# Two transformer blocks in fp32: the second normalization's token factor and shift taken out of the MLP's input

**Trace summary.** The page is one execution under the profiler, slowest core; times in us unless marked ns, Lnnn a source line. Parts: engine busy times, 40 slices in busy tenths (PEclk is TensorE's granted clock), DMA queues, the critical chain, the costliest instruction groups (busy, mean ns, idle before and its releaser), DMA issues.

```text
span 1842.8 us, 38184 instructions
## 1 busy us (share of the span) xinstructions
PE 1701.0 (92%) x13630; PEld 1582.0 (86%) x13630; DVE 1028.3 (56%) x1539; ACT 769.5 (42%) x1086; POOL 31.4 (2%) x48
## 2 busy tenths in 40 slices
PE   3899999899989997988889859999999999999996
PEld 3788888788877877866779859999999999999996
DVE  5445454455556557556665575545554555455565
ACT  5344444334333334444434435434543454345442
POOL 0000000000000000000000000000000000000000
PEclk9899999899998999999999969999999999999998
DMA  7677777588775774654235515555555555555552
GB/s 307 244 267 249 263 262 256 205 290 299 282 275 192 284 279 148 216 193 179 81 116 171 178 62 182 182 182 182 182 183 182 182 183 183 182 182 182 183 182 91
DMA packets 88336, 374.19 MB, mean 203 GB/s; under 512 B 10256, under 2 KB 10768, under 8 KB 75488
## 3 DMA queue, kind: packets, MB, share of 16 engines
q1 hardware_dynamic: 87120, 369.54, 58.0%
q0 software_dynamic: 1168, 4.00, 0.7%
HBM read 371.40 MB, written 2.10 MB: 203 GB/s over the span
## 4 chain that ended last, share of the span: by engine, by line
issue 74%; PE 11%; DVE 11%; ACT 4%; DVEq 1%; POOL 0%; ACTq 0%; DMA 0%; POOLq 0%
DVE lo L1010 3%; PE G L388 3%; PE G L389 2%; PE G L390 2%; ACT hi L693 2%; PE M L594 1%; DVE sm L1291 1%; DVE blk L1304 1%; DVE blk L1010 1%; ACT blk L929 1%; DVE blk L1312 1%; PE S L568 1%; PE S L647 1%; ACT sq L858 0%; DVE t L1057 0%
## 5 line engine op out<-in xcount | busy, mean ns | idle before, releaser
L1010 DVE TENSOR_TENSOR lo<-raw,hi 128x1024 fp32r<-128x1024 f32 x496 | 607.7, 1225 | 439.3 <-ACT hi L693 403.1
L388 PE MATMUL G<-actA,hi 128*128 128x256 f32 x2368 | 690.7, 292 | 32.5 <-DVE actA L1010 31.9
L693 ACT ACTIVATE hi<-raw 128x1024 fp32r<-128x1024 f32 x496 | 525.2, 1059 | 399.5 <-PE G L390 381.0
L389 PE MATMUL G<-actA,lo 128*128 128x256 f32 x2368 | 675.9, 285 | 0.0
L390 PE MATMUL G<-actA,hi 128*128 128x256 f32 x2368 | 675.5, 285 | 0.0
L388 PEld LDWEIGHTS G<-actA,hi 128*128 128x128 f32 x2368 | 459.7, 194 | 91.5 <-issue 73.3
L389 PEld LDWEIGHTS G<-actA,lo 128*128 128x128 f32 x2368 | 460.4, 194 | 0.3
L390 PEld LDWEIGHTS G<-actA,hi 128*128 128x128 f32 x2368 | 459.9, 194 | 0.0
L388 PE MATMUL G<-actB,hi 128*128 128x256 f32 x1536 | 440.8, 287 | 3.0 <-DVE actB L1010 3.0
L389 PE MATMUL G<-actB,lo 128*128 128x256 f32 x1536 | 437.6, 285 | 0.0
L390 PE MATMUL G<-actB,hi 128*128 128x256 f32 x1536 | 437.2, 285 | 0.0
(11 more groups left out here) (161 smaller groups left out, 935.0 us busy)
## 6 DMA issues: line engine op xcount, KB each, us to landing
raw<-stream_dram SPq DMA_DIRECT2D x496, 512.0 KB, 3.4
ada_raw<-w_ada_dram SPq DMA_DIRECT2D x96, 1024.0 KB, 6.2
x_tok<-x_tok_dram SPq DMA_DIRECT2D x1, 2048.0 KB, 7.9
resid<-xT_dram SPq DMA_DIRECT2D x1, 2048.0 KB, 10.5
ctx_tok<-ctx_tok_dram SPq DMA_DIRECT2D x1, 2048.0 KB, 17.9
W<-ctxT_dram POOLq DMA_DIRECT2D x16, 128.0 KB, 5.7
out_dram<-resid SPq DMA_DIRECT2D x4, 512.0 KB, 2.6
ada_raw<-pool_w_dram POOLq DMA_DIRECT2D x1, 1024.0 KB, 4.9
```

Of the source, the lines that this page charges most:

```text
L388: pe.matmul(bank, hi[:, slot, cols], x[:, k, 0:T], start=(k == 0), stop=False, skip_group_check=True)
L389: pe.matmul(bank, lo[:, slot, cols], x[:, k, 0:T], start=False, stop=False, skip_group_check=True)
L693: return act.activation(dst, src, ACT.Copy)
L1010: return dve.tensor_tensor(dst, a, b, op)
```

**Starting point.**

- time, median of 3 runs: 1847.7 us (1846.96 to 1849.94)
- time of the profiled execution: 1844.44 us
- span in the trace: 1842.8 us
- TensorE matmul busy: 1701.0 us (92%), 13630 instructions
- VectorE busy: 1028.3 us (56%)
- ScalarE busy: 769.5 us (42%)
- mean granted TensorE clock: 0.968 of full speed
- DMA: 374.19 MB, 203 GB/s over the span

**Computes.**

```python
def rms_norm_2(x, w):
    xf = x.astype(jnp.float32)
    y = xf * lax.rsqrt(jnp.mean(xf * xf, axis=-1, keepdims=True) + EPS)
    return (y * w.astype(jnp.float32)).astype(x.dtype)

def modulate(h, shift, scale):
    return h * (1.0 + scale) + shift

def squared_relu_mlp(h, w_up, w_down):
    return jnp.square(jax.nn.relu(h @ w_up)) @ w_down

    # in second_block
    x = x + g_a * (jnp.concatenate([attn, pool], axis=-1) @ w_out[layer])
    hm = modulate(rms_norm_2(x, norm_mlp_w[layer]), sh_m, sc_m)
    x = x + g_m * squared_relu_mlp(hm, w_mlp_up[layer], w_mlp_down[layer])
```

**Patch.** Ahead of the MLP each tile of the residual is multiplied only by its feature's scale, as soon as the output projection's unit has updated that tile, and split in two parts; no tile waits for the sums. The shift is put behind the 256 token columns as two more columns, its high and its low part; the first two of the three matmuls of a k tile run over 258 columns, the third over 256. VectorE adds the two extra output columns (`reduce_sum`) and multiplies the 256 others by the token factor, which it has copied to SBUF; ScalarE's relu then reads that product, with the sum as its bias, where it read PSUM before. The sums of squares and the broadcast are issued between the halves of the MLP's first unit and behind that unit.

```diff
@@ TensorE
-            def half_unit(at, j, half, x, ready=None, ready_base=0):
+            def half_unit(at, j, half, x, ready=None, ready_base=0, extra=0):
...
-                bank = G[j % 2][:, 0:T]
+                bank, wide = G[j % 2][:, 0:T], G[j % 2][:, 0:T + extra]
...
-                    pe.matmul(bank, hi[:, slot, cols], x[:, k, 0:T], start=(k == 0), stop=False, skip_group_check=True)
-                    pe.matmul(bank, lo[:, slot, cols], x[:, k, 0:T], start=False, stop=False, skip_group_check=True)
-                    m = pe.matmul(bank, hi[:, slot, cols], x[:, k, T:2 * T], start=False, stop=(k == KT - 1),
+                    pe.matmul(wide, hi[:, slot, cols], x[:, k, 0:T + extra], start=(k == 0), stop=False, skip_group_check=True)
+                    pe.matmul(wide, lo[:, slot, cols], x[:, k, 0:T + extra], start=False, stop=False, skip_group_check=True)
+                    m = pe.matmul(bank, hi[:, slot, cols], x[:, k, T + extra:2 * T + extra], start=False, stop=(k == KT - 1),
...
-            total_sums(2)
-            broadcast()
...
-                pair_units(8, base, actA, inA if g == 0 else None, 2 * KT)
+                if g == 0:
+                    at = At(base)
+                    pe.wait_ge(shift_ready, 1)
+                    half_unit(at, 0, 0, actU, inA, 2 * KT, extra=2)
+                    total_sums(2)
+                    half_unit(at, 0, 1, actU, inA, 2 * KT, extra=2)
+                    broadcast()
+                    up_unit(at, 1)
+                    up_units(7, base + 2)
+                else:
+                    up_units(8, base)
@@ ScalarE, w_out_2 (its four laps are also unrolled)
+                    if not ctx_too:
+                        evacuated(at, j)
+                        act.activation(actU[:, u, 0:T], resid[:, u], ACT.Copy, scale=scale_m[:, u]).then_inc(x_hi, 1)
+                        own(x_hi)
                     square(at, j, (sq[:, j % 2:j % 2 + 1], resid[:, u]))
                     split(at, j)
...
-            for k in range(KT):
-                high(actA[:, k, 0:T], t4[:, k % 4])
@@ ScalarE, up
                         split(at, j, 0)
                         act.wait_ge(inB, i * 2 + (KT * (2 + g) + j - 1))
-                        evacuate(at, j, t4[:, j], ACT.Relu)
+                        evacuated(at, j)
+                        act.activation(t4[:, j], scaled[:, j], ACT.Relu, bias=sm[:, 40 + j:41 + j]).then_inc(relu_done, 1)
+                        own(relu_done)
                         act.activation(actB[:, bass.ds(i * 2 + j, 1), 0:T], t4[:, j:j + 1], ACT.Square).then_inc(nt_hi, 1)
                         own(nt_hi)
                         split(at, j)
@@ VectorE, w_out_2
                     split(at, j)
+                    dve.wait_ge(x_hi, turn.next("x_hi"))
+                    dve.scalar_tensor_tensor(actU[:, u, T + 2:], resid[:, u], scale_m[:, u], actU[:, u, 0:T], ALU.mult,
+                                             ALU.subtract).then_inc(inA, 1)
+                    own(inA)
                     add_squares(j % 2)
...
-            for b in range(4):
-                norm_tiles(4 * b, 4, lambda k: scale_m[:, k:k + 1], lambda k: adav[:, 0, SH_M + k:SH_M + k + 1])
+            seq(dve.tensor_copy(rstd_bc, BC))
@@ VectorE, up
                         split(at, j, 0)
-                        evacuated(at, j)
+                        summed(at, j)
+                        dve.reduce_sum(sm[:, 40 + j:41 + j], G[j % 2][:, T:T + 2], AX.X)
+                        tt(scaled[:, j], G[j % 2][:, 0:T], rstd_bc, ALU.mult).then_inc(evac_done, 1)
+                        split(at, j)
+                        dve.wait_ge(relu_done, turn.next("relu_done"))
                         seq(tt(t4[:, 2 + j], t4[:, j], t4[:, j], ALU.mult))
-                        split(at, j)
                         low(actB[:, u, 0:T], actB[:, u, T:2 * T], t4[:, 2 + j:3 + j], inB)
```

More of the change, by code:

```diff
@@ L38 @@
 PAD = 8
+WIDE = 2 * T + 2
 VEC = {}
@@ L61 @@
     "act q": {"p_turned": 4, "p_copied": 4, "chunk": 1, "ada_copied": 1, "hi_done": 4, "values": 2, "nt_hi": 2, "tile": 2, "es_ready": 2, "probs_ready": 8},
-    "act w_out_2": {"sqs": 4, "sq_ready": 4, "hi_done": 8},
-    "act up": {"nt_hi": 2, "hi_done": 4},
+    "act up": {"relu_done": 2, "nt_hi": 2, "hi_done": 4},
     "act down": {"hi_done": 4},
@@ L69 @@
     "dve q": {"p_turned": 4, "p_copied2": 4, "rot": 2, "seq": 14, "rope_done": 2, "qr_ready": 2, "nt": 2, "inB": 2, "scores": 8, "negmax_ready": 2, "lo_done": 4, "tile": 2, "probs_scaled": 8, "chunk": 1, "ada_added": 1},
-    "dve w_out_2": {"lo_done": 8, "sqs": 4, "sq_added": 4},
-    "dve up": {"seq": 2, "lo_done": 4, "nt": 2, "inB": 2},
+    "dve w_out_2": {"lo_done": 8, "sqs": 4, "sq_added": 4, "x_hi": 4, "inA": 4},
+    "dve up": {"relu_done": 2, "seq": 2, "lo_done": 4, "nt": 2, "inB": 2},
     "dve down": {"lo_done": 4},
@@ L121, in program @@
         resid = sb("resid", [P, KT, T])
-        actA = sb("actA", [P, KT, 2 * T], F32R)
+        actA_all = sb("actA", [P, KT * WIDE], F32R)
+        actA = actA_all[:, 0:KT * 2 * T].rearrange("p (k n) -> p k n", k=KT)
+        actU = actA_all[:].rearrange("p (k n) -> p k n", k=KT)
         actB = sb("actB", [P, KT, 2 * T], F32R)
@@ L146, in program @@
         W = sb("W", [P, 4096])
+        rstd_bc, scaled = W[:, 0:T], W[:, T:3 * T].rearrange("p (s t) -> p s t", s=2)
         diag, adas = W[:, 3328:3584], W[:, 3584:4096]
@@ L237, in program @@
         sink_ready, acc_zero = sem("sink_ready"), sem("acc_zero")
+        x_hi, shift_hi, shift_ready, relu_done = sem("x_hi"), sem("shift_hi"), sem("shift_ready"), sem("relu_done")
         out_ready, out_sent = sem("out_ready"), sem("out_sent")
@@ L664, in _, with up_unit, up_units, pair_units @@
                     unit(At(U_OUT2 + 2, 2, i), j, actB)
-            total_sums(2)
-            broadcast()
-            def pair_units(laps, base, x, ready=None, ready_base=0):
+            def up_unit(at, j):
+                half_unit(at, j, 0, actU, extra=2)
+                half_unit(at, j, 1, actU, extra=2)
+            def up_units(laps, base):
                 with turn.lap(pe, laps, "pe mlp") as i:
                     for j in range(2):
-                        unit(At(base, 2, i), j, x, ready, ready_base)
+                        up_unit(At(base, 2, i), j)
+            def pair_units(laps, base, x):
+                with turn.lap(pe, laps, "pe mlp") as i:
+                    for j in range(2):
+                        unit(At(base, 2, i), j, x)
             for g in range(MLP_GROUPS):
                 base = U_MLP + 2 * KT * g
-                pair_units(8, base, actA, inA if g == 0 else None, 2 * KT)
+                if g == 0:
[9 more added lines that the diff above has]
+                    up_units(8, base)
                 unit(At(base + KT), 0, actB, inB, KT * (2 + g))
@@ L863, in out_body @@
                 for j in range(4):
-                    u = bass.ds(i * 4 + j, 1)
+                    u = slice(i * 4 + j, i * 4 + j + 1) if isinstance(i, int) else bass.ds(i * 4 + j, 1)
                     split(at, j, 0)
@@ L963, in _ @@
             pool_high(3)
-            with turn.lap(act, 4, "act w_out_2") as i:
-                out_body(At(U_OUT2, 4, i), i, False)
-            for k in range(KT):
-                high(actA[:, k, 0:T], t4[:, k % 4])
+            act.wait_ge(scale_ready, 3)
+            act.wait_ge(w_used, 2 * U_OUT2)
+            copy(actU[:, :, T:T + 1], adav[:, 0, SH_M:SH_M + KT].rearrange("p (k a) -> p k a", a=1)).then_inc(shift_hi, 1)
+            own(shift_hi)
+            for i in range(4):
+                out_body(At(U_OUT2 + 4 * i), i, False)
             for g in range(MLP_GROUPS):
@@ L1385, in _ @@
             own(scale_ready)
+            dve.wait_ge(shift_hi, 1)
+            tt(actU[:, :, T + 1:T + 2], adav[:, 0, SH_M:SH_M + KT].rearrange("p (k a) -> p k a", a=1), actU[:, :, T:T + 1],
+               ALU.subtract).then_inc(shift_ready, 1)
+            own(shift_ready)
+            turn.base["inA"] = 2 * KT
             with turn.lap(dve, 4, "dve w_out_2") as i:
@@ L1401, in _ @@
             diagonal(0)
-            dve.wait_ge(scale_ready, 3)
             dve.wait_ge(bc_ready, turn.value("norm"))
-            for b in range(4):
-                norm_tiles(4 * b, 4, lambda k: scale_m[:, k:k + 1], lambda k: adav[:, 0, SH_M + k:SH_M + k + 1])
+            seq(dve.tensor_copy(rstd_bc, BC))
             for g in range(MLP_GROUPS):
```

**Estimate beforehand.** TensorE was taken to bound the MLP at 5.76 us a unit, with the up units' circle at 7.1 us. 1848 - 23 + 76, and some us for a lower clock, gave 1903 us, range 1868 to 1940.

**Effect.** New time over old: 1.0406, so slower.

| | before | changed |
|---|---|---|
| time, median | 1847.33 us (4 runs) | 1920.78 us (4 runs, 1920.08 to 1922.38) |
| time of the profiled execution, span | 1844.44, 1842.8 us | 1920.64, 1919.0 us |
| TensorE matmul busy | 1701.0 us, 92% | 1729.8 us, 90% |
| VectorE, ScalarE busy | 56%, 42% | 55%, 41% |
| mean granted TensorE clock | 0.968 | 0.971 |

The ratio is 1.0406, with a 95% interval of 1.0392 to 1.0419: slower by about 4%. No engine is busier by share than before, and the mean clock is not lower.

A forecast was written before the change was run, and what follows sets the result against it.

The forecast's parts named there:

- The circle's size: Up units: VectorE and ScalarE wait for each other, 7.1 us per unit against TensorE's 5.76, adding 76 us in the MLP.
- A group: Up units of one MLP group: about 15 x 1.34 = 20 us less the small slack, 19 us added.
- The handoffs from one operation to the next: Up units' circle: nine handoffs between operations, 1.3 us in all, on top of 5.8 us of work.
- Why it isn't won back: Down units need the group's last tile, so the up units' lag stays: 19 us in each group.
- The saving: Ahead of the MLP, about 29 us are lost on TensorE; the change saves 23 of them.
- 6 us of waiting: Ahead of the MLP: wait left for sums and broadcast through VectorE and GpSimd behind the last projection unit, 6 us.
- The step that failed: What the change adds lies in the up units, 76 us in the MLP; the sum has no output projection cost.
- the two extra columns: Wider matmuls: 64 x 32 x 2 columns cost TensorE under 2 us.
- a lower clock after stalls: TensorE's clock falls after stalls, adding some us to the sum.
- the strongest counter-case: Up units: handoffs hide, the circle keeps within 5.76 us, only the saving counts, about 1827 us; faster given 0.1.

**Why the prediction held, and where it missed.**

**The cause.** The change made the up units wait in a circle: VectorE's product (new), ScalarE's relu, square and second high part of the weights, VectorE's second low part, square, low part of the output and next first low part, then the next reduction and product. One turn takes 6.98 us where TensorE needs 5.77, and 60 steps of it cost 72.4 us, with 4.8 us more at the ends of the four groups. A second circle of this kind, in the output projection ahead of the MLP, cost 18.1 us, and the shorter gap ahead of the MLP gave back 20.7; together the kernel went from 1847.3 to 1920.8 us. With nothing but ScalarE's order in the up units turned (high part ahead of the relu, the same work) the kernel took 1842.4 us instead of 1920.8, and the four groups 343.1 us instead of 418.8. One more square inside the circle, which lengthened its link by 0.20 us, lengthened each turn by 0.205 us.

**The circle's size.** Forecast were 7.1 us a turn and 76 us for the MLP; measured are 6.98 us and 72.4 + 4.8 = 77.2 us. That they lie so close is in part luck, as misses of both signs cancel. The relu was taken at its duration before, 0.385 us, and took 0.510 with a bias from SBUF; the reduction was taken at about 0.2 us and adds 0.08, as the product starts before it ends. A group was forecast at 20 us less a slack of 1; its steps cost 18.1 us, and 1.2 us came on top behind its last unit. The Trainium skill's "ScalarE: Activation LUTs", in "What ACT_TABLE_LOAD costs", says that each operand given as a pointer to one value per partition adds about 93 ns to an activation, and that activations without a wait overlap by about 93 ns. The trace is near that: the square behind the relu, which reads SBUF as well and has no bias, takes 0.419 us, 91 ns less than the relu (the relu before read PSUM, which may be where the rest of the 125 ns to it comes from), and in the run with one more square the second of two squares starts 0.10 us before the first ends (1131.41 against 1131.51 us). The handoffs from one operation to the next were put at 1.3 us in nine; on the mean turn about 1.2 us are left beside the operations (6.98 less 0.42 + 0.51 + 0.42 + 1.06 + 2 x 1.23 + 2 x 0.43 + 0.08).

**Why it isn't won back.** The forecast said that the down units need the group's last tile. The trace shows it: four waits of TensorE for that tile, 21.3 us in all, behind waits of up to 0.5 us in the units ahead of it.

**The saving.** About 29 us were read as lost ahead of the MLP, 23 of them as saved. From the last output of the projection to the first of the up units 35.2 us fell to 14.5, a saving of 20.7. Where 6 us of waiting were left in the forecast, TensorE waited 8.4 us in one piece for the sums of squares. With ScalarE's order turned in the projection, the same way took 12.3 us, a saving of 22.9.

**The step that failed.** The forecast placed all that is added in the up units, and its sum had no cost in the output projection, where the change adds a scaled copy on ScalarE (0.51 us) and a low part on VectorE (0.49 us). But the second high part of the weights stands behind the copy in ScalarE's order there too, and the projection's outputs already came 5.85 us apart, though TensorE did not wait yet. They rose to 7.06 us, 18.1 us over the stage, and TensorE waited. With only ScalarE's order there turned, the stage took 85.3 us instead of 105.9, and the kernel 1904.6. That term alone is as large as the distance of 17.8 us between the 1903 us forecast and the 1920.8 measured; the other misses (2.3 us less saved, 1.2 us more in the MLP) are small beside it.

**Small terms.** Under 2 us were forecast for the two extra columns; they cost nothing that can be seen: where TensorE sets the pace, its matmuls start 120 ns apart with 258 columns in two of three as with 256. Some us were left for a lower clock after stalls: the down units, which are unchanged, took 2.4 us longer in all, nearly all of it in the first step of each group (5.7 us before, 6.2 to 6.4 in the changed kernel). In the 8 us from 1196 us on, which begin inside a wait of TensorE of 5.26 us for the last tile, the granted clock is 0.79 on the mean, so part of them ran at 1.2 GHz. In the up units it was 1.00.

**What the strongest counter-case was worth.** About 1827 us were named for the case that the circle stays within TensorE's time. With ScalarE's order turned both in the projection and in the up units, the kernel took 1817.9 us: the saving was there, and only ScalarE's program order hid it.

**What to carry to other kernels.**

When a change moves a step from one in-order engine to another, write down the round of waits, each operation and handoff once, and set its sum against the pace of the engine that bounds the stage: two engines busy 54% and 44% of the up units' time bounded it together. Do that at every place where the change adds an operation, also where the added work is small. A round that is already as long as that pace has no room left, as in the projection here. Then look for a piece of work that stands behind the new wait without needing it; here moving the high part of the weights ahead of it gave back 78 us in the up units and 16 in the projection.

**What the hardware showed unexpectedly.**

Behind the sums of squares two 128x128 products of VectorE (L1066) took 3.51 us together in the changed kernel, as in the kernel before at the same place; elsewhere two of them take 0.48 us, and a single one 0.28. Over the same time GpSimd clears `acc`:

```profile
1082.71 3.51 DVE L1066 TENSOR_SCALAR W<-ident,rr 128x128 f32<-128x128 f32 x2 [0.83 <-POOL rr L348]
...
1905.80 0.48 DVE L1066 TENSOR_SCALAR W<-ident,rr 128x128 f32<-128x128 f32 x2 [1.20 <-POOL rr L348]
```

```profile
1082.57 3.50 POOL L372 MEMSET acc<- 128x4096 f32 x1
```

The products start 0.14 us behind the memset and end with it (1086.2 against 1086.1 us), some 3 us later than elsewhere. No run moved the memset, so this is read from the coincidence alone. The Trainium skill's "SBUF — State Buffer", in "Who interferes with whom", says that VectorE's tensor-by-scalar operation can run in a mode that takes a port pair shared with GpSimd, and that the one who comes second is blocked for the whole of the other's instruction; the trace agrees, with 3.51 us against 0.48. What the delay costs depends on what TensorE has to do meanwhile. In the kernel before TensorE waited 5.3 us for these products and with both orders turned 2.3 us, but in the changed kernel not at all: its matmuls were busy with the second half of the first up unit until 1086.3 us.
